# Weight group 0 split ahead of the modulation's biases, and odd chunks of x modulated by ScalarE, in a hybrid decoder layer

## The chip, the cores and the metric

One core of a Trainium2 chip runs the whole layer in one launch. The metric is the time of that launch on the device, in microseconds (us); lower is better. The engines are PE (TensorE; PEld are its weight loads), DVE (VectorE), ACT (ScalarE), POOL (GpSimd) and SP (SyncE, which here only issues DMAs).

## The reference, cut to what matters

The layer works on x of 1024 tokens by 1024 features, and begins like this:

```python
mod = (jax.nn.silu(c) @ w_ada[l] + b_ada[l]).reshape(B, N_ADA, D)
shift1, scale1, gate1, shift2, scale2, gate2 = [mod[:, i, None, :] for i in range(N_ADA)]
h = rms_norm(x, norm_g[l, 0]) * (1.0 + scale1) + shift1
z = h @ w_in[l]          # 1024 x 2560
```

Behind it come a spatial gating unit and a differential attention on the columns of z, an output projection with a gated residual, and an expert network (product-key routing, two stages over 16384 experts), which takes most of the time. The change touches only the four lines above.

## The kernel before, in words

All products on TensorE are made of fp32 values that are split in two parts, "hi" (ScalarE's Copy into the type fp32r) and "lo" (VectorE's subtraction of hi from the value); each product is three matmul passes, hi with hi, hi with lo, lo with hi.

The kernel is a sequence of blocks. In a block each engine has a program of its own, in the order in which it is written, and waits on semaphores; between two blocks there is a barrier of all engines.

**The first block**, `modulate_and_norm`, does three things side by side. (1) The two modulation rows shift1 and scale1: TensorE makes shift1 from 8 pieces of `w_ada` into `ps_m` (L1102), VectorE makes the partial sums of scale1 (`slice_row`, L1140 and L1143), which TensorE later sums over the partitions with a matrix of ones (L1115). VectorE adds the biases to both (`biased(0)`, `biased(1)`, L1147). TensorE turns both rows into columns (L1095, `columns(0)`, `columns(1)`), and VectorE writes them to `mod_cols` (L1158, L1161). `ps_m` is used for both rows, so TensorE's sum of scale1 waits for `biased(0)`. (2) The norm of x: for each of 8 tiles of tokens ScalarE makes the sum of squares (L1068) and its root (L1070), VectorE scales the tile (`scale_rows`, L1129 and L1131), TensorE turns it (L1109), and ScalarE copies it to `x_t` (`copy_turned`, L1062). The squares themselves are written to `squares` and never read. (3) The first group of the input projection's weights, `w_in` group 0 (1 MB): `w.load` (L978, issued by SP behind the 16 loads of `w_ada`), `w.split_hi` on ScalarE (L982), `w.split_lo` on VectorE (L986), each as the last thing in its engine's program. Weight groups lie in `stage`, in two halves; `squares` lies in the first half and the biases in the second.

**The second block**, `in_project`, first modulates `x_t` (8 chunks of 128 features by 1024 tokens) in place: for each chunk VectorE's `tensor_scalar` with the chunk's two columns (L1430), ScalarE's hi (L1282), VectorE's lo (L1427). TensorE's `features(0)` starts with chunk 0 as soon as its lo is there (semaphore `h_lod`), 6 matmuls a chunk (L1339), then goes through the chunks a second time for its other half, and goes on with 9 more weight groups. SP loads later pieces of `w_ada` over the chunks 4 to 7 when their lo is made.

Of the kernel before, what the change touches and what calls it, by code (L numbers as in the profile page):

```python
# [27 lines left out]
ACT = mybir.ActivationFunctionType  # L28
# [3 lines left out]
D = 1024  # L32
DC = D // P
S = 1024
TT = S // P
# [913 lines left out]
COLW = 256  # L949
# [52 lines left out]
def modulate_and_norm(nc, x, c_col, w_ada, b_ada, g_col, ident, ones, c_silu, x_t, mod_cols, gain1, gain2, w, z_t, z_n):  # L1002
# [4 lines left out]
    with ExitStack() as ctx:  # L1007
# [7 lines left out]

        wbuf, xs = z_t[:, 0:NW], z_n
        modb = (gain1, gain2)
        squares = w.raw[:, 0, 0:D // COLW].rearrange("p k n -> p (k n)")
        bias = w.raw[:, 1].rearrange("p (i k) n -> p i (k n)", i=2)
        c_wide = sb("c_silu_wide", [P, DC, P])  # L1020
        gcol = sb("g_col_s", [P, 4, DC])
# [13 lines left out]
        sq_done, rt_done, inv_done, scaled, x_turned, x_copied = map(sem, "sq rt inv scaled turned copied".split())  # L1035
        block = ctx.enter_context(nc.Block())

        @block.sync
        def _(sp):
            sp.dma_start(craw[:], c_col).then_inc(c_in, 16)  # L1040
            for n in range(2 * DC):
                i, k = n % 2, n // 2
                if n >= NW:
                    sp.wait_ge((row_mm, sliced)[i], k - NW // 2 + 1)
                sp.dma_start(wbuf[:, n % NW], w_ada[i, k]).then_inc(w_ld[n % NW], 16)
                if n == NW:
                    sp.dma_start(bias.rearrange("p a b -> p (a b)"), b_ada[0:1, 0:2 * D].to_broadcast([P, 2 * D])).then_inc(b_in, 16)
                    sp.dma_start(gcol[:], g_col).then_inc(g_in, 16)
            sp.wait_ge(sq_done, TT)
            w.load(sp, 0)  # L1050

        @block.scalar
        def _(act):
            for t in range(TT):
                act.dma_start(xs[:, t], x[t * P:t * P + P]).then_inc(x_ld[t], 16)
            act.wait_ge(c_in, 16)
            nc.scalar.activation(c_silu[:], craw[:], ACT.Silu).then_inc(silu_done, 1)
            act.wait_ge(ready, 2)

            def copy_turned(t):  # L1060
                act.wait_ge(x_turned, t + 1)
                nc.scalar.activation(x_t[:, :, t * P:t * P + P], ps_x[:, t % 2], ACT.Copy).then_inc(x_copied, 1)  # L1062

            for t in range(TT):
                act.wait_ge(x_ld[t], 16)
                if t >= 1:
                    act.wait_ge(sq_done, t)
                nc.scalar.activation(squares, xs[:, t], ACT.Square, accum_out=ssq[:, t:t + 1]).then_inc(sq_done, 1)  # L1068
                act.wait_ge(sq_done, t + 1)
                nc.scalar.activation(root[:, t:t + 1], ssq[:, t:t + 1], ACT.Sqrt, bias=eps[:], scale=1.0 / D).then_inc(rt_done, 1)  # L1070
                if t >= 2:
                    copy_turned(t - 2)
            copy_turned(TT - 2)
            copy_turned(TT - 1)
            w.split_hi(nc, act, 0)

        @block.gpsimd
        def _(pool):
# [41 lines left out]
        @block.vector  # L1120
        def _(dve):
            nc.vector.memset(ones[:], 1.0).then_inc(ready, 1)
            nc.vector.memset(eps[:], EPS).then_inc(ready, 1)
            dve.wait_ge(silu_done, 1)
            nc.vector.tensor_copy(c_wide[:], c_silu[:].unsqueeze(2).to_broadcast([P, DC, P])).then_inc(wide_done, 1)

            def scale_rows(t):
                dve.wait_ge(rt_done, t + 1)
                nc.vector.reciprocal(inv[:, t:t + 1], root[:, t:t + 1]).then_inc(inv_done, 1)  # L1129
                dve.wait_ge(inv_done, t + 1)  # L1130
                nc.vector.tensor_scalar(xs[:, t], xs[:, t], inv[:, t:t + 1], None, ALU.mult).then_inc(scaled, 1)  # L1131

            def slice_row(k):


                n = 2 * k + 1
                chunk = wbuf[:, n % NW]
                dve.wait_ge(w_ld[n % NW], 16 * (n // NW + 1))
                if k == 0:
                    nc.vector.tensor_scalar(modb[1][:], chunk, c_silu[:, 0:1], None, ALU.mult).then_inc(sliced, 1)  # L1140
                else:
                    dve.wait_ge(sliced, k)
                    nc.vector.scalar_tensor_tensor(out=modb[1][:], in0=chunk, scalar=c_silu[:, k:k + 1], in1=modb[1][:],  # L1143
                                                   op0=ALU.mult, op1=ALU.add).then_inc(sliced, 1)

            def biased(i):
                nc.vector.tensor_tensor(modb[i][:], ps_m[:].rearrange("p a b -> p (a b)"), bias[:, i], ALU.add).then_inc(mod_done, 1)  # L1147

            for k in range(DC):
                slice_row(k)  # L1150
                scale_rows(k)
            dve.wait_ge(row_mm, DC)
            dve.wait_ge(b_in, 16)
            biased(0)
            dve.wait_ge(sum_mm, 1)
            biased(1)
            dve.wait_ge(cols_mm, 1)
            nc.vector.tensor_copy(mod_cols[:, 1], ps_c[:, :, 0]).then_inc(cols_done, 1)  # L1158
            dve.wait_ge(cols_mm, 2)
            dve.wait_ge(g_in, 16)  # L1160
            nc.vector.scalar_tensor_tensor(out=mod_cols[:, 0], in0=ps_c[:, :, 0], scalar=1.0, in1=gcol[:, 0],  # L1161
                                           op0=ALU.add, op1=ALU.mult).then_inc(cols_done, 1)
            w.split_lo(nc, dve, 0)

    return sems

# [8 lines left out]
def in_project(nc, w, w_ada, b_ada, norm_g, g_col, ident, ones, c_silu, x_t, mod_cols, gain1, gain2, h_hi, h_lo, z_t, z_n, sgu_ln,  # L1175
# [6 lines left out]
    with ExitStack() as ctx:  # L1182
        sb = lambda n, s, d=F32: ctx.enter_context(nc.sbuf_tensor(n, s, d))
        sem = lambda n: ctx.enter_context(nc.semaphore("f2_" + n))
# [25 lines left out]
        table = z_n[:, 4:4 + HEADS_A, SW:SW + RLEN]  # L1210
        ps_table = [t[:, i, 0:RLEN] for t in (ps_m, ps_c) for i in range(2)]
        used, mm_done, copied = sem("used"), sem("mm"), sem("copied")
        h_full, h_hid, h_lod = sem("h_full"), sem("h_hi"), sem("h_lo")
        w_ld = [sem(f"ada_in{i}") for i in range(NW)]
        bias_in, gain_in, gcol_in = sem("bias_in"), sem("gain_in"), sem("gcol_in")
# [61 lines left out]

        @block.scalar
        def _(act):
            for k in range(DC):  # L1280
                act.wait_ge(h_full, k + 1)
                nc.scalar.activation(h_hi[:, k], x_t[:, k], ACT.Copy).then_inc(h_hid, 1)  # L1282
            w.split_hi(nc, act, 1)
            for p in range(NP):
                if p == 7:
                    for h in range(HEADS_A):
                        act.wait_ge(tb_mm, 1)
                        nc.scalar.activation(table[:, h], ps_table[h], ACT.Copy).then_inc(tb_copied, 1)
                if p == 8:

                    act.wait_ge(tb_st, 16)
                    act.wait_ge(mix_mm, TT)
                for j in range(base[p + 1] - base[p]):
                    act.wait_ge(mm_done, base[p] + j + 1)
                    if p in QUADS:
                        col = COLW * (p - 2) if p < 4 else SW + COLW * (p - 8)
                        nc.scalar.activation(z_n[:, 2 * j:2 * j + 2, col:col + COLW], ps[:, j % 2, :, 0:COLW],
                                             ACT.Gelu_apprx_tanh if p < 4 else ACT.Copy).then_inc(copied, 1)
                    else:
                        m = 2 * p + j if p < 2 else 2 * p - 4 + j  # L1300
                        if m == TT:
                            act.wait_ge(sliced, DC * ROWS)
                        nc.scalar.activation(z_t[:, m], ps[:, j], ACT.Gelu_apprx_tanh if p < 2 else ACT.Copy,
                                             scale=DH ** -0.5 if p in (4, 5) else 1.0).then_inc(copied, 1)
                if p + 2 < NP:
                    act.wait_ge(used, p + 1)
                    w.split_hi(nc, act, p + 2)
                if p == 4:
                    act.wait_ge(agg, TT)
                    act.wait_ge(eps_ready, 1)  # L1310
                    nc.scalar.activation(lnr[:], mv[:, :, 1], ACT.Sqrt, bias=eps[:]).then_inc(root, 1)
# [109 lines left out]
        def _(dve):  # L1421
# [3 lines left out]
            def h_lo_part(k):  # L1425
                dve.wait_ge(h_hid, k + 1)
                nc.vector.tensor_tensor(h_lo[:, k], x_t[:, k], h_hi[:, k].bitcast(F32), ALU.subtract).then_inc(h_lod, 1)  # L1427

            for k in range(DC):
                nc.vector.tensor_scalar(x_t[:, k], x_t[:, k], mod_cols[:, 0, k:k + 1], mod_cols[:, 1, k:k + 1],  # L1430
                                        ALU.mult, ALU.add).then_inc(h_full, 1)
                if k:
                    h_lo_part(k - 1)
            h_lo_part(DC - 1)
            w.split_lo(nc, dve, 1)

# [682 lines left out]
```

## Time and profile before

| | us |
|---|---|
| median of 3 runs | 2789.14 |
| lowest and highest | 2785.7, 2793.26 |
| the profiled execution, its own time | 2789.24 |
| its span, first to last instruction | 2787.5 |
| PE busy | 2637.0 (95%) |
| DVE busy | 2326.2 (83%) |
| ACT busy | 1259.6 (45%) |
| POOL busy | 1096.6 (39%) |

The span is what the trace covers; the execution's own time has 1.7 us more around it. The first block ends at about 52 us and the second at about 306 us of the span. A time in a row of the trace is counted from the span's start.

### The profile page before, as it was taken

The numbers are of one execution on the slowest core, as the hardware profiler recorded it, in microseconds if no ns is written. First come the engines' busy times: TensorE is split into PE (matmuls) and PEld (weight loads), VectorE is DVE, ScalarE is ACT, GpSimd is POOL, SyncE is SP. The second block draws the span as 40 slices with busy tenths as digits, with TensorE's granted clock in tenths as the row PEclk, the third lists the DMA queues.
The fourth block names the chain that finished last, engine by engine and source line by source line (L and its number), as shares of the span: only waits on it lengthen the run. The fifth ranks groups of instructions, "written<-read, shape, count | busy, mean of one in ns | idle before, by whom it ended". The sixth has DMA issues, their size and how long they took to land.

```text
span 2787.5 us, 42389 instructions
## 1 busy us (share of the span) xinstructions
PE 2637.0 (95%) x15091; PEld 2334.3 (84%) x15091; DVE 2326.2 (83%) x4262; ACT 1259.6 (45%) x2432; POOL 1096.6 (39%) x779
## 2 busy tenths in 40 slices
PE   6999787889989999999999999988999999999998
PEld 3878655768879999999999999987888888788886
DVE  5462586448999999999999876759999999999998
ACT  4111484222222499999999972222222222222222
POOL 0000000002124444444445655535666666566662
PEclk9999998999999999999999999999999999999999
DMA  6640002223448789999999999989999999999996
GB/s 244 243 166 13 10 1 91 76 85 123 135 147 290 270 298 319 326 317 327 315 328 338 406 398 401 367 316 364 406 405 394 406 406 406 394 406 403 401 405 251
DMA packets 326102, 794.38 MB, mean 285 GB/s; under 512 B 28832, under 2 KB 127808, under 8 KB 324416
## 3 DMA queue, kind: packets, MB, share of 16 engines
q0 software_dynamic: 110592, 402.70, 38.5%
q1 hardware_dynamic: 195776, 343.68, 34.5%
q10 hardware_dynamic: 19584, 46.15, 4.2%
q8 instruction: 76, 1.25, 0.2%
q14 instruction: 74, 0.61, 0.1%
HBM read 694.11 MB, written 98.30 MB: 284 GB/s over the span
## 4 chain that ended last, share of the span: by engine, by line
PE 43%; DVE 17%; DMA 9%; issue 7%; ACT 1%; SPq 0%; DVEq 0%; ACTq 0%
PE ps_up L418 36%; DVE row_sum L120 11%; DMA stage<-v_cols 6%; PE ps_g L465 5%; DMA stage<-expert_act 3%; PE ps_y L829 2%; DVE acc L883 1%; DVE coef_lo L904 1%; ACT v_hi L796 1%; PE ps_g L433 1%; DVE fetched L115 1%; DMA fetched<-v_cols,row_index 0%; DVE topi L525 0%; DVE col_lo L510 0%; SPq L756 0%
## 5 line engine op out<-in xcount | busy, mean ns | idle before, releaser
L97 POOL DMA_INDIRECT fetched<-u_rows,row_index x384 | 552.6, 1439 | 687.9 <-DVE row_act L115 571.2
L97 POOL DMA_INDIRECT fetched<-v_cols,row_index x384 | 539.8, 1406 | 357.6 <-DVE row_sum L120 302.0
L418 PE MATMUL ps_up<-h_hi,col_hi 128*128 128x320 f32 (+1 forms) x2288 | 553.1, 322 | 22.8 <-DVE col_lo L510 13.8
L418 PE MATMUL ps_up<-h_lo,col_hi 128*128 128x320 f32 (+1 forms) x2288 | 545.2, 318 | 0.0
L418 PE MATMUL ps_up<-h_hi,col_lo 128*128 128x320 f32 (+1 forms) x2288 | 544.7, 318 | 0.0
L120 DVE SCALAR_TENSOR_TENSOR row_sum<-fetched,row_act,row_sum 128x1024 f32<-128x1024 f32 x381 | 487.9, 1281 | 2.0 <-DMA fetched<-v_cols,row_index 0.6
L115 DVE CUSTOM_DVE_ANT_0 fetched<-fetched,h_rows_then_gates 128x1024 f32<-128x1024 f32 x384 | 451.9, 1222 | 21.9 <-DMA fetched<-u_rows,row_index 11.2
L829 PE MATMUL ps_y<-v_hi,coef_hi 128*128 128x512 f32 x1280 | 399.5, 394 | 34.4 <-DVE coef_lo L904 30.9
L796 ACT ACTIVATE v_hi<-stage 128x1024 fp32r<-128x1024 f32 x128 | 136.0, 1062 | 634.0 <-DMA stage<-v_cols 630.5
L418 PEld LDWEIGHTS ps_up<-h_hi,col_hi 128*128 128x128 f32 x2288 | 385.1, 189 | 34.2 <-issue 24.0
L418 PEld LDWEIGHTS ps_up<-h_hi,col_lo 128*128 128x128 f32 x2288 | 388.1, 188 | 10.9
L418 PEld LDWEIGHTS ps_up<-h_lo,col_hi 128*128 128x128 f32 x2288 | 388.2, 188 | 10.8
L829 PE MATMUL ps_y<-v_lo,coef_hi 128*128 128x512 f32 x1280 | 397.0, 392 | 0.0
L829 PE MATMUL ps_y<-v_hi,coef_lo 128*128 128x512 f32 x1280 | 396.4, 391 | 0.0
L829 PEld LDWEIGHTS ps_y<-v_hi,coef_hi 128*128 128x128 f32 x1280 | 239.9, 189 | 92.5 <-issue 30.8
L829 PEld LDWEIGHTS ps_y<-v_lo,coef_hi 128*128 128x128 f32 x1280 | 241.7, 189 | 50.6
L829 PEld LDWEIGHTS ps_y<-v_hi,coef_lo 128*128 128x128 f32 x1280 | 241.8, 189 | 50.6
L368 ACT ACTIVATE second_gate<-key_distance,gate_t,minus_gate_t 128x128 f32<-128x128 f32 x640 | 255.7, 482 | 2.7
L510 DVE TENSOR_TENSOR col_lo<-stage,col_hi 128x1024 fp32r<-128x1024 f32 x142 | 174.1, 1226 | 92.6 <-ACT col_hi L316 91.2
L402 ACT ACTIVATE stage<-ps_up 128x640 f32<-128x640 f32 x128 | 89.3, 697 | 270.2 <-PE ps_up L418 270.1
L364 ACT ACTIVATE key_distance<-iota,idx_t 128x128 f32<-128x128 f32 x640 | 195.8, 394 | 20.6 <-DVEq L636 19.8
L900 DVE TENSOR_TENSOR v_lo<-stage,v_hi 128x1024 fp32r<-128x1024 f32 x128 | 156.4, 1222 | 9.9 <-ACT v_hi L796 9.0
(248 smaller groups left out, 3452.9 us busy)
## 6 DMA issues: line engine op xcount, KB each, us to landing
stage<-cols SPq DMA_DIRECT2D x144, 512.0 KB, 7.2
stage<-v_cols SPq DMA_DIRECT2D x128, 512.0 KB, 8.3
expert_act<-stage ACTq DMA_DIRECT2D x128, 320.0 KB
stage<-expert_act SPq DMA_DIRECT2D x128, 320.0 KB, 6.4
z_t<-w_ada SPq DMA_DIRECT2D x48, 512.0 KB, 6.4
expert_gate<-g_buf SPq DMA_DIRECT2D x40, 512.0 KB, 12.0
g_raw<-expert_gate SPq DMA_DIRECT2D x64, 320.0 KB, 9.7
h_rows_then_gates<-expert_gate SPq DMA_DIRECT2D x64, 320.0 KB, 9.7
```

The costliest lines, as they stand in the source:

```text
L97: nc.gpsimd.indirect_dma_start(self.buf[:, n % NBUF], None, rows, bass.IndirectOffsetOnAxis(ap=self.at[:, tile, k:k + 1], axis=0)).then_in ...
L115: nc.vector.tensor_tensor_reduce(out=row, in0=row, in1=self.h[:, tile], scale=1.0, scalar=0.0, op0=ALU.mult, op1=ALU.add, accum_out=pick). ...
L120: nc.vector.scalar_tensor_tensor(out=total[:, tile], in0=row, scalar=pick, in1=total[:, tile], op0=ALU.mult, op1=ALU.add).then_inc(self.co ...
L364: far = nc.scalar.activation(distance[:, t], iota[:], ACT.Abs, bias=idx_t[:, 1, t0 + t:t0 + t + 1], scale=-1.0)
L368: hot = nc.scalar.activation(second_gate[:, g % 2, t], distance[:, t], ACT.Relu, bias=gate_t[:, t0 + t:t0 + t + 1], scale=minus_gate_t[:, ...
L402: nc.scalar.activation(res[:, b, 0:TD].rearrange("p (a t) -> p a t", a=2), ps_up[:, b, :, 0:HD], ACT.Gelu_apprx_tanh).then_inc(res_done, 1)
L418: mm = pe.matmul(ps_up[:, b, half, 0:width], w[:, b, k], h[:, k, a:a + width], start=(k == 0 and i == 0), stop=(k == DC - 1 and i == 2))
L465: mm = pe.matmul(ps_g[:, b, t], first_hot[:, b, t], second_gate[:, b, t], start=True, stop=True)
L510: nc.vector.tensor_tensor(c_lo[:, n % 2], raw[:, n % 2], c_hi[:, n % 2].bitcast(F32), ALU.subtract).then_inc(lo_done, 1)
L796: nc.scalar.activation(v_hi[:, p, j], v_raw[:, b], ACT.Copy).then_inc(vhi_done, 1)
L829: mm = pe.matmul(slot(d)[:, half], c[:, p, j, d * P:d * P + P], v[:, p, j, half * HALF:half * HALF + HALF], start=opens and j == 0 and i = ...
L900: nc.vector.tensor_tensor(v_lo[:, p, j], v_raw[:, b], v_hi[:, p, j].bitcast(F32), ALU.subtract).then_inc(vlo_done, 1)
```

## The change

In the first block, `squares` goes to `gain1`, a buffer that is written by `biased(0)` only afterwards, and no longer to `stage`. SP's wait for the last sum of squares ahead of `w.load(sp, 0)` is gone; that wait now stands on VectorE ahead of `biased(0)`. ScalarE splits the weight group ahead of its last two `copy_turned`, VectorE splits it ahead of the two `biased`. In the second block, ScalarE modulates the odd chunks (Identity with the chunk's two columns as scale and bias), VectorE the even ones, and VectorE's subtractions go in pairs.

```diff
-        squares = w.raw[:, 0, 0:D // COLW].rearrange("p k n -> p (k n)")
+        squares = gain1[:]
...
-            sp.wait_ge(sq_done, TT)
             w.load(sp, 0)
...
                 if t >= 2:
                     copy_turned(t - 2)
+            w.split_hi(nc, act, 0)
             copy_turned(TT - 2)
             copy_turned(TT - 1)
-            w.split_hi(nc, act, 0)
...
             for k in range(DC):
                 slice_row(k)
                 scale_rows(k)
+            w.split_lo(nc, dve, 0)
             dve.wait_ge(row_mm, DC)
             dve.wait_ge(b_in, 16)
+            dve.wait_ge(sq_done, TT)
             biased(0)
...
-            w.split_lo(nc, dve, 0)
...
         @block.scalar
         def _(act):
-            for k in range(DC):
-                act.wait_ge(h_full, k + 1)
+            for k in range(0, DC, 2):
+                nc.scalar.activation(x_t[:, k + 1], x_t[:, k + 1], ACT.Identity, bias=mod_cols[:, 1, k + 1:k + 2],
+                                     scale=mod_cols[:, 0, k + 1:k + 2]).then_inc(h_odd, 1)
+                act.wait_ge(h_full, k // 2 + 1)
                 nc.scalar.activation(h_hi[:, k], x_t[:, k], ACT.Copy).then_inc(h_hid, 1)
+                act.wait_ge(h_odd, k // 2 + 1)
+                nc.scalar.activation(h_hi[:, k + 1], x_t[:, k + 1], ACT.Copy).then_inc(h_hid, 1)
             w.split_hi(nc, act, 1)
...
-            for k in range(DC):
+            for k in range(0, DC, 2):
                 nc.vector.tensor_scalar(x_t[:, k], x_t[:, k], mod_cols[:, 0, k:k + 1], mod_cols[:, 1, k:k + 1],
                                         ALU.mult, ALU.add).then_inc(h_full, 1)
                 if k:
+                    h_lo_part(k - 2)
                     h_lo_part(k - 1)
+            h_lo_part(DC - 2)
             h_lo_part(DC - 1)
             w.split_lo(nc, dve, 1)
```

VectorE at the end of the first block, before: `gain` are the modulation rows, `wi_lo` is the weight group's lo part, behind everything.

```order
L1131 TENSOR_SCALAR z_n<-z_n,x_inv 128x1024 [waits f1_inv]
L1147 TENSOR_TENSOR gain<-ps_m,stage 128x1024 [waits f1_b_in,f1_row_mm]
L1147 TENSOR_TENSOR gain<-ps_m,stage 128x1024 [waits f1_sum_mm]
L1158 COPY mod_cols<-ps_c 128x8 [waits f1_cols_mm]
L1161 SCALAR_TENSOR_TENSOR mod_cols<-ps_c,g_col_s 128x8 [waits f1_g_in,f1_cols_mm]
L986 TENSOR_TENSOR wi_lo<-stage,wi_hi 128x2048 [waits wi_hi_done]
```

And the same place of VectorE's program in the changed kernel (its lines have moved by one):

```order
L1130 TENSOR_SCALAR z_n<-z_n,x_inv 128x1024 [waits f1_inv]
L986 TENSOR_TENSOR wi_lo<-stage,wi_hi 128x2048 [waits wi_hi_done]
L1146 TENSOR_TENSOR gain<-ps_m,stage 128x1024 [waits f1_sq,f1_b_in,f1_row_mm]
L1146 TENSOR_TENSOR gain<-ps_m,stage 128x1024 [waits f1_sum_mm]
L1159 COPY mod_cols<-ps_c 128x8 [waits f1_cols_mm]
L1162 SCALAR_TENSOR_TENSOR mod_cols<-ps_c,g_col_s 128x8 [waits f1_g_in,f1_cols_mm]
```

The subtraction, which waits for ScalarE's hi part of the weights, has moved from behind the four steps on the modulation rows to ahead of them.

ScalarE at the end of the first block and the beginning of the second, before (`ps_x` are the turned tiles, `h_hi` the hi parts of the modulated chunks):

```order
L1062 ACTIVATE z_t<-ps_x 128x8x128 [waits f1_turned] x3
L982 ACTIVATE wi_hi<-stage 128x2048 [waits wi_in0]
L1007 UNCONDITIONAL_BRANCH
L1278 UNCONDITIONAL_BRANCH [waits barrier_Pool_Activation_PE_DVE_SP_release]
L1282 ACTIVATE h_hi<-z_t 128x1024 [waits f2_h_full] x8
```

And in the changed kernel:

```order
L1061 ACTIVATE z_t<-ps_x 128x8x128 [waits f1_turned]
L982 ACTIVATE wi_hi<-stage 128x2048 [waits wi_in0]
L1061 ACTIVATE z_t<-ps_x 128x8x128 [waits f1_turned] x2
L1007 UNCONDITIONAL_BRANCH
L1279 UNCONDITIONAL_BRANCH [waits barrier_Pool_Activation_PE_DVE_SP_release]
L1282 ACTIVATE z_t<-z_t,mod_cols 128x1024
L1285 ACTIVATE h_hi<-z_t 128x1024 [waits f2_h_full]
L1287 ACTIVATE h_hi<-z_t 128x1024 [waits f2_h_odd]
```

The hi part of the weights has moved ahead of two copies of turned tiles; in the second block three instructions for two chunks, which repeat four times, stand where there was one for each chunk. No table load stands among them.

## Rows read from the trace of the kernel before

**Rows 1.** Windows: stretch, length, busy PE, PEld, DVE, ACT, POOL, clock, DMA, GB/s

```profile
50.00:306.00 256.00, 246.62 (x1512) 209.66 (x1512) 114.22 (x112) 50.51 (x52) 1.09 (x1) 0.99 0.34 124
306.00:600.00 294.00, 230.33 (x1208) 171.51 (x1208) 200.37 (x325) 159.67 (x342) 1.80 (x1) 0.91 0.15 49
```

**Rows 2.** Timeline of VectorE: start, length in us, line, [idle before, releaser]

```profile
43.93 1.22 DVE L1147 TENSOR_TENSOR gain<-ps_m,stage 128x1024 f32<-128x1024 f32 x1
...
49.83 0.17 DVE L1161 SCALAR_TENSOR_TENSOR mod_cols<-ps_c,g_col_s 128x8 f32<-128x8 f32 x1 [1.25 <-PE ps_c L1095]
49.91 2.28 DVE L986 TENSOR_TENSOR wi_lo<-stage,wi_hi 128x2048 fp32r<-128x2048 f32 x1
52.61 1.53 DVE L1430 TENSOR_SCALAR z_t<-z_t,mod_cols 128x1024 f32<-128x1024 f32 x2 [0.42 <-PEq L1007]
54.55 1.23 DVE L1427 TENSOR_TENSOR h_lo<-z_t,h_hi 128x1024 fp32r<-128x1024 f32 x1 [0.40 <-ACT h_hi L1282]
55.69 0.81 DVE L1430 TENSOR_SCALAR z_t<-z_t,mod_cols 128x1024 f32<-128x1024 f32 x1
56.41 1.22 DVE L1427 TENSOR_TENSOR h_lo<-z_t,h_hi 128x1024 fp32r<-128x1024 f32 x1
57.55 0.80 DVE L1430 TENSOR_SCALAR z_t<-z_t,mod_cols 128x1024 f32<-128x1024 f32 x1
...
65.70 2.43 DVE L1427 TENSOR_TENSOR h_lo<-z_t,h_hi 128x1024 fp32r<-128x1024 f32 x2
```

**Rows 3.** Timeline of SyncE's queue

```profile
36.39 16.41 SPq L978 DMA_DIRECT2D stage<-w_in  x2
```

**Rows 4.** Line L978 between 30 and 60 us: its two loads' time to landing

```profile
DMA to landing us min/median/max: 5.4/6.6/7.9
```

**Rows 5.** Windows of one us with PE alone: busy, clock, DMA share, GB/s

```profile
43.00:44.00 1.00, 0.00 (x0) 1.00 0.08 33
```

**Rows 6.** Timeline of ScalarE

```profile
35.31 0.19 ACT L1068 ACTIVATION_READ_ACCUMULATOR stage<-z_n 128x1 f32 x1
...
46.12 1.90 ACT L982 ACTIVATE wi_hi<-stage 128x2048 fp32r<-128x2048 f32 x1
53.46 2.00 ACT L1282 ACTIVATE h_hi<-z_t 128x1024 fp32r<-128x1024 f32 x2 [5.44 <-DVE z_t L1430]
```

**Rows 7.** Timeline of PE at the end of the first block and in the second

```profile
44.07 1.09 PE L1109 MATMUL ps_x<-ident_f,z_n 128*128 128x128 f32 x8 [1.20 <-DVE z_n L1131]
45.29 1.96 PE L1115 MATMUL ps_m<-gain,ones_f 128*128 128x512 f32 x4
...
55.92 1.19 PE L1339 MATMUL ps_z<-h_hi,wi_hi 128*128 128x512 f32 x2 [6.13 <-DVE h_lo L1427]
...
59.47 0.65 PE L1339 MATMUL ps_z<-h_lo,wi_hi 128*128 128x512 f32 x2
...
68.92 0.62 PE L1339 MATMUL ps_z<-h_lo,wi_hi 128*128 128x512 f32 x2
69.39 0.62 PE L1339 MATMUL ps_z<-h_hi,wi_lo 128*128 128x512 f32 x2
```

**Rows 8.** Timeline of PE behind an earlier idle stretch

```profile
25.56 1.97 PE L1109 MATMUL ps_x<-ident_f,z_n 128*128 128x128 f32 x8 [5.79 <-DVE z_n L1131]
```

**Rows 9.** Windows of one us with PE alone, where the granted clock changes

```profile
22.00:23.00 1.00, 0.00 (x0) 0.50 1.03 422
...
52.00:53.00 1.00, 0.00 (x0) 0.85 0.00 0
...
59.00:60.00 1.00, 1.00 (x5) 0.74 0.00 0
```

**Rows 10.** Groups by form, ScalarE: count | busy us, mean ns

```profile
L368 ACT ACTIVATE second_gate<-key_distance,gate_t,minus_gate_t 128x128 f32<-128x128 f32 x640 | 255.7, 482 | 2.7
L364 ACT ACTIVATE key_distance<-iota,idx_t 128x128 f32<-128x128 f32 x640 | 195.8, 394 | 20.6 <-DVEq L636 19.8
...
L1282 ACT ACTIVATE h_hi<-z_t 128x1024 fp32r<-128x1024 f32 x8 | 8.4, 1058 | 10.5 <-DVE z_t L1430 10.5
```

More of the change, by code:

```diff
@@ L1212, in in_project @@
         used, mm_done, copied = sem("used"), sem("mm"), sem("copied")
+        h_odd = sem("h_odd")
         h_full, h_hid, h_lod = sem("h_full"), sem("h_hi"), sem("h_lo")
```

## The prediction, made before the changed kernel ran

> **What bounds the kernel now.** I first read the windows by block. In the second block TensorE is busy for 246.62 of 256 us [rows 1], so what moves its first matmul moves the end of that block, and over the barriers everything behind it. The stretch before is different: there the order of the engines decides. So I went through the timelines of the first 70 us.
>
> At the end of the first block VectorE adds the biases at 43.93 (`biased(0)`), ends the columns at 49.83 + 0.17 = 50.0, then does the subtraction on weight group 0 (49.91, 2.28 us), and the second block starts on it at 52.61, 0.42 behind that subtraction's end at 52.19 [rows 2]. So VectorE ends the block, and 52.19 - 50.0 = 2.2 us of it is the subtraction. I call the start of the second block T; before, T = 52.61.
>
> In the second block VectorE takes 0.72 us for a chunk's modulation and 1.14 for its lo (55.69, 56.41, 57.55), 1.86 a chunk; the last lo ends at 65.70 + 2.43 = 68.13, T + 15.5 [rows 2]. TensorE starts at 55.92, 0.14 behind the first lo (54.55 + 1.23). A chunk is three groups of two matmuls. Four groups last until 59.47 (3.55 us, at the low clock); at the high clock a group takes 0.46 (68.92 to 69.39). The 24th group, the last of this pass, starts at 69.39, so the pass ends at 69.85 = T + 17.2 [rows 7]. Without waits it would be 3.55 + 20 x 0.457 = 12.7 us and end at 68.6: 1.2 us of the pass are waits for VectorE.
>
> **The load isn't earlier.** SP issues it at 36.39 [rows 3], and the wait that the change removes was over at 35.31 + 0.19 = 35.5, with the last sum of squares [rows 6]. SP was held by the `w_ada` loads ahead of it, which stay. The two loads of that line in this stretch took 5.4 and 7.9 us to land [rows 4]. I give 7.9 to the first: it shares the queue with the last of `w_ada`, and DMA still moves a little at 43 us [rows 5]. It lands at 44.3. The squares cost the same in another buffer, and VectorE's new wait for them is over since 35.5.
>
> **First block.** ScalarE's split took 1.90 us [rows 6]; it now starts at 44.3, not at 46.12, and ends at 46.2. It holds two copies of turned tiles back; TensorE's last transposes don't wait for these, and `x_t` isn't read before T, so that is free (they end near 48.2). But VectorE now stands at this split, and behind it are all four steps on the modulation rows. Its subtraction runs 46.2 to 48.5, `biased(0)` starts at 48.5 and not at 43.93: **4.6 us late**. TensorE's sum of scale1 waits for that (45.29, 0.14 behind the end of `biased(0)` at 45.15 [rows 2, 7]), and the columns wait for the sum. The subtraction is no longer behind them: **2.2 us less**. T moves by +2.4.
>
> **The clock.** TensorE's last transposes end at 44.07 + 1.09 = 45.16 [rows 7]; the sum now starts near 49.9, after 4.7 us of idleness. When TensorE stood still from 25.56 - 5.79 = 19.8, the granted clock was at half by 22.0 [rows 8, 9]; when it stopped near 49.8, with the columns' transposes, it fell near 52.7 [rows 2, 9]. So the fall from 2.4 to 1.2 GHz came 2.2 and 2.9 us into the idleness, less than 4.7. It came back near 59.5, 3.6 us after TensorE resumed at 55.92 [rows 7, 9]. The sum takes 1.96 us at the high clock [rows 7] and lies wholly, or nearly, in 3.6 us at the low one: I take **1.8 us more**. The bounds are 0 (the clock stays) and 1.96 + 2 x 0.88 = 3.7 (the two groups of transposes slow too; eight of them took 1.97 instead of 1.09 [rows 7, 8]). T moves by +4.2 in all, to 56.8.
>
> The Trainium skill speaks against the change here: "TensorE: Matmul & The Clock Gate", section "Why this matters for your kernels", advises against idle gaps between bursts of matmuls, since the clock then goes back to half; the rows on the clock agree with it. By that rule the sum has the 1.8 us, without it 2790.6 comes out (rival 2).
>
> **Second block.** VectorE loses half of its modulations: for two chunks 0.72 + 2 x 1.14 = 3.0 us instead of 3.7 [rows 2]. ScalarE gets them. No row has its Identity on 1024 columns with two operands per partition. The nearest: a Copy of this size takes 1.058, and from one such operand to two an instruction goes from 394 to 482 ns [rows 10], 0.09 each, so 1.24. Bounds are 1.06 (they cost nothing) and 1.24 + 0.18. Two Copies back to back took 2.00 rather than 2.12, an overlap of 0.12 [rows 6]. Two chunks: 1.24 + 2 x 1.06 - 3 x 0.12 = 3.0 us. Both engines go at 3.0. The Identity ahead of the first Copy makes its end T + 2.2; the lo of chunk 0 is then at T + 2.3 to 3.5, where it started at T + 1.9 before, so TensorE starts at T + 3.6, **0.3 later** than before (T + 3.3). ScalarE's last hi ends near T + 12.1, the last lo near T + 13.5. TensorE, unhindered, needs chunk 7 at T + 3.6 + 12.7 - 1.4 = T + 14.9, so its waits vanish: **1.2 us less**. The upper bound of the Identity adds 0.18 x 4 = 0.7 to 13.5, still below 14.9. At the start TensorE has stood still for about 4 us and is cold again, as before. This block gives 0.9 us. SP's loads over chunks 4 to 7 come some 2 us earlier after T; TensorE doesn't wait for them.
>
> The Trainium skill, "ScalarE: Activation LUTs", section "What ACT_TABLE_LOAD costs", prices such an instruction directly: 186 ns + 0.833 ns a column + 93 ns for each pointer operand, which is an estimate of 1.225 us; no run here shows it yet, and the sum would be the same by it.
>
> **The sum.** +4.6 - 2.2 + 1.8 - 1.2 + 0.3 = +3.3 us on the profiled execution's 2789.24: 2792.5. That execution lies 0.1 above the median of 2789.14, so I predict **2792.4 us**. Behind the second block nothing is changed, and barriers carry the shift on.
>
> **Rivals.**
> 1. *The split hides in VectorE's waits, and the kernel gets faster.* Then the subtraction's 2.2 us leave the end of the block and 0.9 come from the second: 2789.1 - 3.1 = 2786.0. For it VectorE must be done with the subtraction when `biased(0)` could start: the load has to land by 43.93 - 2.28 - 1.90 = 39.8, 3.4 us after its issue. The fastest of this line took 5.4 [rows 4]; with that it lands at 41.8, the split ends at 43.7, `biased(0)` starts near 46.2, and with the clock high -0.8 remains. Chance 0.06.
> 2. *The clock stays high* over the 4.7 us. For it: the falls came at 2.2 and 2.9 us into an idle stretch, so the moment varies. 2792.4 - 1.8 = 2790.6. If it also stays high at the start of the second block, where TensorE then is bound by the last lo (T + 13.5 + 1.4 = T + 14.9, not T + 16.3), another 1.4 goes: 2789.2. Chance 0.20.
> 3. *The clock stays low for the sum and both groups of transposes*: +3.7 instead of +1.8, 2794.3. Chance 0.10.
> 4. *The other side: slower by over 0.3%.* The 294 us behind the second block run at a mean clock of 0.91 [rows 1]: 0.18 of them, 53 us, at half, up to 26 us lost. TensorE stands still for short whiles there, and which of them brings the clock down depends on when they come; a shift of 3 us can change that. From 5.1 us on, a fifth of the 26, it decides (3.3 + 5.1 = 8.4 us); at a third it is 8.8, and the time 2801. Against it: the three runs of the same kernel, whose starts differ in such ways, lie within 7.6 us. Chance 0.05, and 0.03 for the same thing with the other sign (2784 or less).
>
> **How the numbers follow.** The forecast itself has the remaining 0.56. A measurement of this kernel can't tell less than about 0.3%, 8.4 us, from no change. Forecast and rivals 1 to 3 lie between 2786.0 and 2794.3, all within it: 0.92, of which I give 0.02 away to the scatter of three runs (their lowest is 3.4 below the median, their highest 4.1 above). So faster 0.04, same 0.90, slower 0.06. The range takes the mechanism's ends, with the scatter beyond the forecast's side: 2786 to 2797.
>
> **What the next profile would show.** SP's load at 36.4 and its landing near 44.3 as before; ScalarE's split from 44.3; VectorE's subtraction at 46.2 and `biased(0)` near 48.5; the granted clock at 0.5 between 48 and 53 us, and TensorE's sum taking over 3 us; the columns done near 56.4 and the second block starting near 56.8 (55.0 if the clock stayed); ScalarE's Identity at 1.24 us; TensorE's first matmul of the block 3.6 us after its start, and its pass over the 8 chunks without a wait, in 12.7 us. The forecast is wrong if the load lands before 42 us, if the sum takes 2 us, if ScalarE's three instructions take well over 3.4 us for two chunks (then TensorE waits again), or if the blocks behind the second differ by more than the shift.

## The result and the profile after

| | before | changed |
|---|---|---|
| median, us | 2789.24 | 2794.12 |
| lowest to highest of 20 runs | 2785.7 to 2796.49 | 2789.65 to 2801.17 |
| span of the profiled execution | 2787.5 | 2790.8 |

The ratio of the changed kernel's runs to those of before is 1.0014, with a 95% interval of 1.0008 to 1.0021: slower by 3.9 us (2.2 to 5.9), half of what the forecast called no change. This ratio is worked out over all the runs and is not that of the two medians, which lie 4.9 us apart; the interval holds both. Twenty runs thus tell a change of 0.14% from none, where the prediction put the limit near 0.3%. The 3.3 us of the forecast lie inside too, and its 2792.4 us is 1.7 below the measured median. By the time alone rival 3, with 2794.3, would be nearer: what tells the two apart is the trace.

VectorE's timeline of the changed kernel at the end of the first block and in the second (start, length in us), to be read against [rows 2]:

```profile
43.57 0.75 DVE L1130 TENSOR_SCALAR z_n<-z_n,x_inv 128x1024 f32<-128x1024 f32 x1
46.57 2.29 DVE L986 TENSOR_TENSOR wi_lo<-stage,wi_hi 128x2048 fp32r<-128x2048 f32 x1 [2.24 <-ACT wi_hi L982]
48.78 1.22 DVE L1146 TENSOR_TENSOR gain<-ps_m,stage 128x1024 f32<-128x1024 f32 x1
53.61 1.23 DVE L1146 TENSOR_TENSOR gain<-ps_m,stage 128x1024 f32<-128x1024 f32 x1 [3.62 <-PE ps_m L1114]
...
56.16 0.17 DVE L1162 SCALAR_TENSOR_TENSOR mod_cols<-ps_c,g_col_s 128x8 f32<-128x8 f32 x1 [1.25 <-PE ps_c L1094]
56.74 1.53 DVE L1435 TENSOR_SCALAR z_t<-z_t,mod_cols 128x1024 f32<-128x1024 f32 x2 [0.41 <-PEq L1007]
58.84 2.36 DVE L1432 TENSOR_TENSOR h_lo<-z_t,h_hi 128x1024 fp32r<-128x1024 f32 x2 [0.56 <-ACT h_hi L1285]
...
67.92 2.36 DVE L1432 TENSOR_TENSOR h_lo<-z_t,h_hi 128x1024 fp32r<-128x1024 f32 x2 [0.67 <-ACT h_hi L1285]
```

The bracket at 46.57 is the new wait: 2.24 us on ScalarE's split. Behind it the bias is added at 48.78, 4.85 us later than before, and the second bias waits 3.62 us for TensorE, where it waited 2.14. The second block starts at 56.74, 4.1 us late. Its last lo ends at 70.28, 13.5 us after its start (15.5 before).

ScalarE's and SyncE's timelines show why the wait is there and how ScalarE's share of the modulation went, against [rows 3, 6]:

```profile
44.62 1.91 ACT L982 ACTIVATE wi_hi<-stage 128x2048 fp32r<-128x2048 f32 x1 [5.41 <-DMA stage<-w_in]
46.44 1.92 ACT L1061 ACTIVATE z_t<-ps_x 128x1024 f32<-128x1024 f32 x2
56.61 1.24 ACT L1282 ACTIVATE z_t<-z_t,mod_cols 128x1024 f32<-128x1024 f32 x1 [8.26 <-PEq L1007]
57.76 1.04 ACT L1285 ACTIVATE h_hi<-z_t 128x1024 fp32r<-128x1024 f32 x1
58.71 1.04 ACT L1287 ACTIVATE h_hi<-z_t 128x1024 fp32r<-128x1024 f32 x1
59.65 1.23 ACT L1282 ACTIVATE z_t<-z_t,mod_cols 128x1024 f32<-128x1024 f32 x1
```

```profile
36.55 20.37 SPq L978 DMA_DIRECT2D stage<-w_in  x2
```

The load is issued at 36.55, as late as before, and ScalarE idles 5.41 us for it. Three instructions for two chunks take 3.04 us (56.61 to 59.65), the Identity 1.24.

TensorE's timeline, against [rows 7]:

```profile
44.38 1.09 PE L1108 MATMUL ps_x<-ident_f,z_n 128*128 128x128 f32 x8 [1.13 <-DVE z_n L1130]
50.14 3.43 PE L1114 MATMUL ps_m<-gain,ones_f 128*128 128x512 f32 x4 [4.67 <-DVE gain L1146]
53.41 1.04 PE L1094 MATMUL ps_c<-ident_f,gain 128*128 128x128 f32 x8
...
60.21 1.19 PE L1344 MATMUL ps_z<-h_hi,wi_hi 128*128 128x512 f32 x2 [4.09 <-DVE h_lo L1432]
...
72.29 0.62 PE L1344 MATMUL ps_z<-h_hi,wi_lo 128*128 128x512 f32 x2
72.75 0.62 PE L1344 MATMUL ps_z<-h_hi,wi_hi 128*128 128x512 f32 x2
```

And the clock in windows of one us (length, PE busy, granted clock, DMA share, GB/s):

```profile
45.00:46.00 1.00, 0.47 (x5) 1.00 0.00 0
46.00:47.00 1.00, 0.00 (x0) 0.65 0.00 0
...
52.00:53.00 1.00, 1.00 (x3) 0.50 0.00 0
53.00:54.00 1.00, 1.00 (x8) 0.94 0.00 0
```

The clock fell to 1.2 GHz soon after TensorE ran out of work at 45.5 and came back near 53.1; the sum took 3.43 us, not 1.96, and the transposes behind it ran at 2.4 GHz. The pass over the 8 chunks has no wait; its 25th group, the first of the next pass, starts at 72.75, 2.9 us later than before (69.84). The third block starts 3.4 us later (310.20 against 306.79) and the span is 3.3 us longer.

### The profile page after: what moved, and what is told of

The parts are those of the page before. It is cut to its first block, busy times and chain, and to the rows that moved or that the text cites. A ratio compares the mean times of both kernels' runs of the same rounds, so it can differ in the third digit from the quotient of the medians.

```text
span 2790.8 us, 42389 instructions
## 1 busy us (share of the span) xinstructions
PE 2638.2 (95%) x15091; PEld 2334.7 (84%) x15091; DVE 2323.6 (83%) x4258; ACT 1263.2 (45%) x2436; POOL 1096.4 (39%) x779
## 4 chain that ended last, share of the span: by engine, by line
PE 42%; DVE 17%; DMA 9%; issue 7%; ACT 1%; POOL 1%; SPq 0%; DVEq 0%; ACTq 0%
PE ps_up L418 36%; DVE row_sum L120 11%; DMA stage<-v_cols 7%; PE ps_g L465 5%; DMA stage<-expert_act 2%; DVE acc L883 1%; DVE coef_lo L904 1%; PE ps_y L829 1%; ACT v_hi L796 1%; POOL fetched L97 1%; PE ps_g L433 1%; DVE fetched L115 1%; DVE topi L525 0%; DVE col_lo L510 0%; SPq L756 0%
```

## The experiments

The theory on trial: the cost is made in the first block, by what queues on VectorE behind its subtraction (4.6 us, of which 2.2 come back) and by the clock that falls meanwhile (1.5 to 1.8), and the second block gives about 0.9 back. Its rivals: the second block's three ScalarE instructions cost; the moved load, squares or copies cost; the late load alone decides.

The table reads every trace at the same places; each kernel has one trace. "Bias" is the start of `biased(0)`, "sum" the length of TensorE's sum of scale1, "start" VectorE's first modulation of the second block, "pass end" the start of TensorE's 25th group there. Times in us from the span's start.

| kernel | bias | sum | start | pass end | against before | ratio to before, 95% interval |
|---|---|---|---|---|---|---|
| before | 43.93 | 1.96 | 52.61 | 69.84 | | |
| changed | 48.78 | 3.43 | 56.74 | 72.75 | +2.9 | 1.0014 (1.0008 to 1.0021) |
| e1, second block only | 44.26 | 1.96 | 52.94 | 69.60 | -0.2 | 1.0002 (0.9993 to 1.0011) |
| e2, first block only | 49.97 | 3.75 | 58.25 | 75.49 | +5.6 | 1.0006 (0.9997 to 1.0015) |
| e3, subtraction behind | 43.96 | 1.95 | 52.64 | 68.97 | -0.9 | 0.9992 (0.9983 to 1.0001) |
| e4, 10 fillers | 48.51 | 1.88 | 58.67 | 74.81 | +5.0 | 1.0029 (1.0018 to 1.0040) |
| e5, early load | 44.98 | 3.75 | 53.99 | 70.98 | +1.1 | 1.0000 (0.9991 to 1.0008) |
| e6, early load and split | 45.25 | 1.96 | 51.73 | 67.86 | -2.0 | 0.9992 (0.9982 to 1.0002) |
| e7, 5 fillers | 47.87 | 1.96 | 54.36 | 71.36 | +1.5 | 1.0006 (0.9997 to 1.0015) |
| e8, split in the gap | 43.78 | 1.96 | 50.27 | 66.78 | -3.1 | 0.9985 (0.9977 to 0.9994) |
| e9, subtraction between | 43.31 | 1.95 | 50.94 | 68.06 | -1.8 | 0.9997 (0.9988 to 1.0006) |

The intervals of the time leave three kernels apart from before: the changed one and e4, slower, and e8, faster. All others hold 1. So the arguments below rest on positions in the traces; the times are too coarse to decide them. Nor does a position at the pass's end go through the rest unchanged: at the third block's start the shift against before is +3.4 in the changed kernel, +0.9 in e1, +5.8 in e2, +0.8 in e3, +6.1 in e4, +2.8 in e5, -2.4 in e6, +3.2 in e7, -1.4 in e8 and -0.5 in e9, between 0.4 less and 1.7 more than at the pass's end. The last section shows two things that add to it there.

### e1 and e2: each block's part alone

e1 has the first block of before and the second of the changed kernel; e2 the other way round. The diffs are the two halves of the one shown above.

> Only the second block's part of the change; the first block is that of before. Theory (VectorE's stand at the weight split in the first block costs, the shared modulation gains): the second block starts at 52.6 us as before, TensorE's first matmul of it comes 0.3 us later (56.2), its pass over the 8 chunks has no waits (12.7 us) and ends near 68.9 instead of 69.85; time 0.9 us below before, within 0.3%. Rival (ScalarE's three instructions for two chunks make TensorE wait, so this part is what costs): the pass ends at 70 us or later, and the time is 1 to 4 us above before.

> Only the first block's part; the second block is that of before. Theory: the second block starts near 56.7 us, 4.1 later than before, and its first pass lasts as before (17.2 us from the start to the pass's end), so it ends near 73.9; time 4 us above before. Rival (the second block's part costs): start below 53 us, time as before.

The second block's part costs nothing: in e1 the pass ends 0.2 us before that of before, although the whole trace is 0.3 late at its bias (44.26 against 43.93). From the block's start to the pass's end it takes 16.7 us, before 17.2. The waits of TensorE are gone, but the gain is smaller than 0.9, because the low clock lasted 4.6 us after TensorE's start in this execution, and 3.6 before. The gain is in fact the difference between a pass that waits for VectorE and one that runs as the clock lets it; start to pass end was 17.2 us in before and in e2, and between 16.0 and 17.1 in the nine kernels with the new second block (the changed one and all experiments but e2).

e2 carries the cost. Its last tile was scaled 1.5 us late already (44.73, and 43.26 before), from the arrival of `w_ada`, and its weight group was issued 1.3 us late (37.64, and 36.39 before). Without that its second block starts 58.25 - 52.61 - 1.5 = 4.1 us late, or 4.4 with the 1.3, near the theory's 4.1. The time doesn't show the 4 us that were expected: by the ratio it is 1.7 us (-0.8 to 4.2).

### e3 and e9: where VectorE's subtraction stands

```diff
-            w.split_lo(nc, dve, 0)      # e3 and e9: not ahead of biased(0)
             dve.wait_ge(row_mm, DC)
...
             biased(0)
+            w.split_lo(nc, dve, 0)      # e9 only
             dve.wait_ge(sum_mm, 1)
             biased(1)
...
+            w.split_lo(nc, dve, 0)      # e3 only, behind the columns
```

> The changed kernel, but VectorE's subtraction on weight group 0 goes back behind the columns; ScalarE's split stays ahead of its last two copies and SP's wait stays gone. Theory (the cost is what queues on VectorE behind its wait for the split, and the clock that falls meanwhile): biased(0) is back at 44, the clock stays at 1.0 through the sum of scale1 (1.96 us), the second block starts at 52.6 and the pass ends near 68.9; time 0.9 below before. Rival (ScalarE's held copies or the moved squares cost): biased(0) or the start of the second block is late by 2 us or more although VectorE's order is the old one.

> The changed kernel (late load), but VectorE's subtraction stands between biased(0) and biased(1). Theory (the cost is what is queued behind the subtraction and how late that was going to be anyway): biased(0) is back at 44, TensorE's sum runs beside VectorE's wait at the high clock, the subtraction ends near 48.9, biased(1) is 1.5 us late, the 2.2 at the end are gone: the second block starts near 52.0, its pass ends near 68.3, time 1.5 us below before. Rival (any place ahead of the columns costs some 4 us): the second block starts at 54 or later.

In e3 the bias, the sum and the second block's start are those of before to 0.03 us, with the load's wait gone, the squares moved and ScalarE's split ahead of its copies. So these three are free up to there, and the place of the subtraction is all of the cost. VectorE in e3:

```profile
43.96 1.22 DVE L1146 TENSOR_TENSOR gain<-ps_m,stage 128x1024 f32<-128x1024 f32 x1
...
49.95 2.28 DVE L986 TENSOR_TENSOR wi_lo<-stage,wi_hi 128x2048 fp32r<-128x2048 f32 x1
```

e9's timelines of VectorE and, last, of ScalarE:

```profile
43.31 1.23 DVE L1146 TENSOR_TENSOR gain<-ps_m,stage 128x1024 f32<-128x1024 f32 x1
45.61 2.29 DVE L986 TENSOR_TENSOR wi_lo<-stage,wi_hi 128x2048 fp32r<-128x2048 f32 x1 [1.07 <-ACT wi_hi L982]
47.82 1.22 DVE L1146 TENSOR_TENSOR gain<-ps_m,stage 128x1024 f32<-128x1024 f32 x1
```

```profile
43.66 1.91 ACT L982 ACTIVATE wi_hi<-stage 128x2048 fp32r<-128x2048 f32 x1 [4.34 <-DMA stage<-w_in]
```

The subtraction still waits for the split, but the sum of scale1 (44.69 to 46.64) runs beside that wait and not behind it. From its bias to the second block's start e9 takes 7.6 us, before 8.7, the changed kernel 8.0, and e9's bias is not late. Its start, 50.94, is a us better than expected. That isn't the early bias (43.31), behind which VectorE waits 1.07 us anyway: the load landed by 43.66, and by 44.62 in the changed kernel, and the subtraction ended at 47.90 instead of 48.86. With the later landing e9 would start near 51.9, an estimate from these rows, 0.7 us ahead of before, and some 1.0 us of its 1.8 at the pass's end is the luck of this load.

### e4 and e7: TensorE kept busy

```diff
                 mm.then_inc(x_turned, 1)
+            for _ in range(FILL):       # 10 in e4, 5 in e7; nobody reads the product
+                pe.matmul(ps_c[:, 0:4].rearrange("p k n -> p (k n)"), ident[:], xs[:, 0, 0:HALF], start=True, stop=True)
             pe.wait_ge(ready, 1)
```

> The changed kernel with 10 more matmuls of 512 columns on TensorE behind the last transposes of x, whose product nobody reads; they fill some 4.7 us of its idleness ahead of the sum of scale1. Theory (the idleness brings the clock down, and that costs 1.5 to 1.8 us): the granted clock stays 1.0, the sum takes 1.96 us instead of 3.43, the second block starts near 55.2 instead of 56.7, time 1.5 us below the changed kernel. Rival (the sum's 3.43 us come from something else, such as its start behind a semaphore): it stays over 3 us. If the fillers run longer than the wait, the sum starts late by that much and the gain shrinks.

> The changed kernel with 5 instead of 10 more matmuls (each turned out to be two instructions of 0.44 us, so 10 took 8.75 us and held the sum back to 53.6). 5 take 4.4 us, from 45.0 to 49.4. Theory (idleness brings the clock down and that costs 1.5 us): the granted clock stays 1.0, the sum starts behind biased(0) near 50.0 and takes 1.9 us instead of 3.43, the second block starts near 55.1 instead of 56.7. Rival: the sum still takes over 3 us, or starts later than 50.3.

I had counted a filler as 0.47 us; it is two instructions. TensorE in e4:

```profile
45.03 8.75 PE L1112 MATMUL ps_c<-z_n,ident_f 128*128 128x512 f32 x20
53.62 1.88 PE L1117 MATMUL ps_m<-gain,ones_f 128*128 128x512 f32 x4
```

The fillers held the sum back to 53.62, 3.9 us behind the bias's end at 49.73, and that kernel is the slowest of all, 1.0029. But its sum took 1.88. e7 has the right number:

```profile
44.13 4.46 PE L1112 MATMUL ps_c<-z_n,ident_f 128*128 128x512 f32 x10
49.24 1.96 PE L1117 MATMUL ps_m<-gain,ones_f 128*128 128x512 f32 x4 [0.65 <-DVE gain L1149]
```

The clock was 1.00 throughout, the sum took 1.96 us, and from the bias to the second block's start it is 6.5 us instead of 8.0: the fallen clock cost 1.5 us in the changed kernel. The start is 54.36, also helped by a bias that came 0.9 early, with the load's landing (43.72). Not all of it stays: the clock fell again in the second block and was low for 5.3 us after TensorE's start there, 3.2 in the changed kernel, so from its start to the pass's end e7 takes 17.0 us and not 16.0. The pass ends 1.4 us ahead of the changed kernel's, of which the filled clock gave 0.5. In the whole time e7 can't be told from the changed kernel, whose ratio lies inside e7's interval.

### e5, e6 and e8: the load that does come earlier

```diff
             for n in range(2 * DC):
                 i, k = n % 2, n // 2
+                if n == EARLY:          # 10
+                    w.load(sp, 0)
                 if n >= NW:
                     sp.wait_ge((row_mm, sliced)[i], k - NW // 2 + 1)
...
-            w.load(sp, 0)
...
+                if t == 5:              # e8: ScalarE's split; e6 has it at t == 6, behind copy_turned
+                    w.split_hi(nc, act, 0)
                 if t >= 2:
                     copy_turned(t - 2)
-            w.split_hi(nc, act, 0)
...
             for k in range(DC):
+                if k == 5:              # e8: VectorE's subtraction; e6 has it at the last k
+                    w.split_lo(nc, dve, 0)
                 slice_row(k)
                 scale_rows(k)
-            w.split_lo(nc, dve, 0)
```

e5 has the first edit alone, with both splits where the change put them.

> The changed kernel, but SP issues the load of weight group 0 ahead of the eleventh load of w_ada instead of behind the sixteenth, near 25 us, where the DMA queues run empty for some 3 us. Theory A, as rival 1 of the prediction had it (the split then hides in VectorE's waits): the second block starts near 50.4 us. Theory B (VectorE's program still has the subtraction between the last tile's scaling, which ends at 44.0, and biased(0), so 2.2 us are only moved from behind the columns to ahead of them): biased(0) starts near 46.2, the second block at 52.6 if the clock stays up over 2.4 us of idleness of TensorE, up to 54.4 if not; with the second block's gain the time is 0.9 us below before. In both the load lands before 36 us.

> As the one with the early load, but ScalarE's split stands behind its seventh tile and VectorE's subtraction ahead of its last slice_row, where it waits 1.9 us for w_ada. Theory: the subtraction runs from 40.0 to 42.3, the last slice_row is 0.4 us late, the subtraction is gone from both ends of the path: the second block starts near 50.8, TensorE's pass over the 8 chunks ends near 67.1, time 2.7 us below before. Rival (the load takes DMA from the last pieces of w_ada, and these come late by what it took, up to 2.5 us): the second block starts at 52.6 or later.

> Early load, with ScalarE's split ahead of its fourth copy of a turned tile and VectorE's subtraction ahead of its sixth slice_row, where it waited 5 us. Theory: the subtraction runs from 33.1 to 35.4 and costs nothing; w_ada's last pieces land earlier since 1 MB no longer stands among them, biased(0) starts near 42.9 and the second block near 49.4, its pass over the 8 chunks ends near 65.7 instead of 69.85 before; time 4.2 us below before, 0.15%. Rival (ScalarE's held copies make TensorE's turning late): biased(0) at 43.9 or later, second block at 50.5 or later.

e5 settles what rival 1 of the prediction got wrong. SP issued the load at 24.96, ScalarE split it at 38.91, and VectorE still went:

```profile
42.10 0.75 DVE L1132 TENSOR_SCALAR z_n<-z_n,x_inv 128x1024 f32<-128x1024 f32 x1
42.77 2.28 DVE L987 TENSOR_TENSOR wi_lo<-stage,wi_hi 128x2048 fp32r<-128x2048 f32 x1
44.98 1.22 DVE L1148 TENSOR_TENSOR gain<-ps_m,stage 128x1024 f32<-128x1024 f32 x1
```

There is no wait, but the subtraction's 2.2 us stand between the last tile's scaling and the bias: no arrival time of the load can hide them, only another place in VectorE's program. So theory B held, with the clock falling: the start is 53.99 (up to 54.4 expected). The bias came 1.2 us earlier than theory B had it, since the last tile was scaled at 42.10, and the low clock cost more, the first transposes behind the sum too. The clock fell 1.7 us into a pause of only 2.3 us:

```profile
45.00:46.00 1.00, 0.00 (x0) 0.84 0.00 0
46.00:47.00 1.00, 0.66 (x1) 0.50 0.00 0
```

e8 has the place. VectorE before its sixth `slice_row`, and ScalarE:

```profile
32.88 2.29 DVE L987 TENSOR_TENSOR wi_lo<-stage,wi_hi 128x2048 fp32r<-128x2048 f32 x1 [2.46 <-ACT wi_hi L983]
35.86 1.28 DVE L1145 SCALAR_TENSOR_TENSOR gain<-z_t,c_silu,gain 128x1024 f32<-128x1024 f32 x1 [0.69 <-DMA z_t<-w_ada]
```

```profile
30.94 1.91 ACT L983 ACTIVATE wi_hi<-stage 128x2048 fp32r<-128x2048 f32 x1 [1.05 <-DMA stage<-w_in]
```

After the subtraction VectorE still waits 0.69 us for `w_ada`, so it cost nothing. The bias starts at 43.78, near that of before; that it would come a us earlier, as expected, did not happen: `w_ada`'s last piece was used at 41.72, hardly earlier than before, since the pieces behind the load were themselves issued later (the next one at 30.86, before 29.97). With the same early load e5 has 29.84 there and e6 30.97, so this differs between executions by as much. The second block starts at 50.27, 2.3 us early, the pass ends 3.1 early, and **e8 is faster than before: 0.9985, 0.9977 to 0.9994**, 4.2 us (1.7 to 6.4), medians 2786.42 and 2791.07 side by side. Of the 3.1 us its own trace still has 1.4 at the third block. e6, which came to the place a us later than expected (40.99) and whose subtraction pushed the last `slice_row` to 43.19, gets 2.0 us at the pass's end and 0.9992, an interval that touches 1.

## Why the prediction came out right

**The load isn't earlier.** Right: 36.55 against 36.39, landed by 44.6 (expected 44.3). e5 shows the other side: put between other loads it comes at 25.

**VectorE's stand.** Right: the subtraction at 46.57 (46.2), the bias at 48.78 (48.5), +4.85 us where the sum has 4.6; the subtraction's 2.2 us at the block's end are gone. The 0.25 more are the load, which landed 0.3 later than expected. The last tile was late by as much (43.57, not 43.26), so without the new wait the bias of this execution would have been 0.3 late too. e3 and e9 show that the place is the cause. ScalarE's held copies ended at 48.4, 8 us before anything read them, and e3 has them held at no cost.

**The clock.** Right in kind, 1.5 us instead of 1.8: the clock fell near 46.3 and rose near 53.1, so it was high again for the sum's end. Rival 2 would have had a sum of 1.96, rival 3 slow transposes; the changed kernel showed neither (the transposes took 1.04 and 1.06), but e5 had the first group of rival 3's slow transposes, 1.92 us, and e7 with its fillers what rival 2 stands for. The step's reasoning from a length was weaker than it looked: it took the two falls, 2.2 and 2.9 us into a pause, as a sign of how long a pause must be. In the changed kernel the fall came 0.8 us into it, and in e5 1.7 us into a pause of 2.3. How far into the idleness the clock fell differed in each of these rows, and what decides it was not tested.

**The second block.** The start of TensorE was 60.21 - 56.74 = 3.5 us after the block's (3.6), 0.2 later than before instead of 0.3; the waits of the pass are gone; its end is 16.0 us after the start (16.3) where it was 17.2, so 1.2 us came back where the sum has 0.9. The 0.3 more is in part luck: the clock was low for 3.2 us after TensorE's start here, the least of all nine kernels with this block, and 3.6 before. ScalarE took 3.04 us for two chunks (3.0), its Identity 1.24 (1.24). The estimate of 1.225 us from the figures of the Trainium skill ("ScalarE: Activation LUTs", "What ACT_TABLE_LOAD costs") agrees. Over these nine kernels the block's part ranges from 0.1 to 1.2, by how long the clock stayed low (5.5 us after TensorE's start in e9, which has the 0.1).

**The sum.** 4.85 - 2.2 + 1.5 - 1.2 = 2.9 at the end of the pass, 3.4 at the third block, 3.3 in the span, and 3.9 (2.2 to 5.9) over 20 runs. Nothing shows that the 0.6 between 3.3 and 3.9 is more than scatter. That the span has just the forecast's 3.3 is luck in its decimals: the terms missed by +0.25, -0.3 and -0.3, and behind the pass the shift went from 2.9 to 3.4 at the third block, 2.0 at the fifth and 3.3 at the end. The mechanism is right, and its size to about half a us at the pass's end.

**Rival 1's price was wrong**: "the load has to land by 39.8" left out that VectorE's program has the subtraction behind the last tile's scaling. With the load landed by 31 (e5) the bias still starts 2.1 us behind that scaling's end. The -3.1 us exist at the pass's end, but only with the subtraction moved into a gap (e8).

**Rival 4.** The blocks behind the second do differ by single microseconds. From the third block's start to the fifth's (GpSimd's first instruction there) it is 294.5 us in before, 293.0 in the changed kernel, 295.8 in e2: 1.4 us of the shift came back there, and in e2 1.3 were added; the other kernels lie between 293.1 and 295.4. That is of the size of the shift and far from the 5.1 us that this rival needed. What makes it was not isolated. So the prediction's "barriers carry the shift on" holds to about 1.5 us here, and not to the tenth.

## What to carry to other kernels

Work that is moved ahead in a strict queue takes everything behind it along: ask when its input arrives, and what waits at the old and at the new place, before asking whether it is needed early. The early place paid most where the input was early too and the place was a gap that the engine already had (e8); with the late input it still paid a little where the engine waits for TensorE anyway (e9). Here the same 2.2 us of subtraction made the second block start 4.1 us late in one place and 2.3 us early in another. Where such a wait leaves TensorE without work, add what a fallen clock costs on the critical matmuls behind it, here 1.5 us, but don't count on getting all of it back: in e7 a longer low clock behind it took 1.0 away again.

## What was not expected of the hardware

The clock also fell while TensorE was busy. e1, in windows of two us, around two waits of 0.35 and 0.26 us:

```profile
222.00:224.00 2.00, 1.50 (x11) 1.00 0.00 0
224.00:226.00 2.00, 1.74 (x10) 1.00 0.00 0
226.00:228.00 2.00, 2.00 (x7) 1.00 0.00 0
228.00:230.00 2.00, 2.00 (x6) 0.56 0.00 0
230.00:232.00 2.00, 2.00 (x7) 0.59 0.65 245
232.00:234.00 2.00, 2.00 (x21) 1.00 0.40 147
```

TensorE does transposes of 128 columns and small matmuls of 383 columns on 32 rows there, and then dense ones. Of the kernels here e1, e4 and e9 had such a fall at this place, the others not, with the same program there: from the last step on the columns to the last gating step VectorE's timeline has 37.3 us in e1 (225.08 to 262.38) and 35.8 in before (225.69 to 261.47), so the fall cost 1.5 us.

And a stretch of TensorE-bound matmuls of 256 columns has two speeds at the same granted clock of 1.00. ScalarE's copies behind it show them: before at 115.00 and 120.44, 5.44 us apart; the changed kernel at

```profile
112.66 0.60 ACT L1302 ACTIVATE z_n<-ps_z 128x512 f32<-128x512 f32 x1 [3.37 <-PE ps_z L1363]
118.31 0.60 ACT L1302 ACTIVATE z_n<-ps_z 128x512 f32<-128x512 f32 x1 [5.06 <-PE ps_z L1363]
```

5.65 us apart for the same 48 matmuls, the whole group 0.8 us longer; it is a part of what moves the shift from +2.9 at the pass's end to +3.4 at the third block. e3, e5, e6, e7 and e8 were slow here, e1, e2, e4 and e9 fast; no row shows a wait. What picks the speed stays open. Both came and went between these traces by 1.5 and 0.8 us, as much as most of the effects here, which is why an early position in the trace told these kernels apart where their times did not. Whether they also come and go between runs of one kernel, and so make up a part of its scatter of about 10 us, is not shown: each kernel has one trace.
